# Seven tiles of the first expert table multiplied with all tokens on TensorE, their later choices not gathered

**Trace summary.** The page is one execution under the profiler, slowest core; times in us unless marked ns, Lnnn a source line. Parts: engine busy times, 40 slices in busy tenths (PEclk is TensorE's granted clock), DMA queues, the critical chain, the costliest instruction groups (busy, mean ns, idle before and its releaser), DMA issues.

```text
span 464.4 us, 4873 instructions; the slowest of 8 cores (461.6 to 464.4 us)
## 1 busy us (share of the span) xinstructions
PE 283.6 (61%) x1740; PEld 118.9 (26%) x1740; DVE 156.9 (34%) x339; ACT 57.7 (12%) x98; POOL 68.2 (15%) x76
## 2 busy tenths in 40 slices
PE   0499879656956566557547657324305476698674
PEld 0396344111822122101013225123102122132011
DVE  0323111000401000000020074779999899940001
ACT  3421210000001000200000003006022150001000
POOL 2100000000000000000000012334413243457100
PEclk9999899999975655565657567557655597979657
DMA  7999999999999999999999999999999999999991
GB/s 215 334 339 346 337 339 346 343 308 338 344 345 341 350 347 316 334 339 346 344 344 342 344 310 339 339 341 335 349 343 343 320 342 329 337 339 341 335 316 64
DMA packets 22639, 152.13 MB, mean 328 GB/s; under 512 B 3768, under 2 KB 4024, under 8 KB 4156
## 3 DMA queue, kind: packets, MB, share of 16 engines
q1 hardware_dynamic: 13104, 94.51, 60.2%
q0 software_dynamic: 9216, 56.86, 36.2%
q10 hardware_dynamic: 296, 0.45, 0.4%
HBM read 161.80 MB, written 0.26 MB: 349 GB/s over the span
## 4 chain that ended last, share of the span: by engine, by line
SPq 34%; DMA 23%; issue 14%; DVE 13%; PE 12%; ACT 1%; DVEq 1%; POOL 0%; POOLq 0%; ACTq 0%
SPq L261 34%; DMA ring<-weights 15%; DMA ring<-expert_v,v_idx 6%; DVE xnT L925 5%; PE ps L362 3%; DVE x_nat L933 3%; DMA x_nat<-x_window 2%; PE ps L327 2%; PE ps L577 2%; PE ps L352 1%; PE ps L479 1%; PE ps L525 1%; ACT x_nat L601 0%; PE ps L342 0%; PE ps L369 0%
## 5 line engine op out<-in xcount | busy, mean ns | idle before, releaser
L327 PE MATMUL ps<-ring,xnT 128*32 128x256 f32 (+1 forms) x512 | 67.3, 552 | 32.2 <-DMA ring<-weights 32.2
L925 DVE SCALAR_TENSOR_TENSOR xnT<-ring,ps 128x2048 f32<-128x2048 f32 x32 | 71.3, 2283 | 0.2 <-DVE x_nat L916 0.2
L299 POOL DMA_INDIRECT ring<-expert_u,idx x32 | 30.2, 943 | 208.7 <-DVE idx L885 151.7
L577 PE MATMUL ps<-ring,x_nat 128*32 128x512 f32 x256 | 40.8, 750 | 16.1 <-DMA ring<-expert_v,v_idx 15.1
L327 PEld LDWEIGHTS ps<-ring,xnT 128*32 128x32 f32 (+1 forms) x512 | 23.9, 139 | 75.3 <-issue 72.6
L455 PE MATMUL ps<-ring,mixT 128*32 128x512 f32 x128 | 29.1, 996 | 19.5 <-DMA ring<-weights 17.9
L308 POOL DMA_INDIRECT ring<-expert_v,v_idx x32 | 32.4, 1013 | 35.8 <-DVE xnT L925 22.7
L327 PE MATMUL ps<-ring,work 128*32 128x256 f32 x256 | 24.0, 521 | 15.0 <-DMA ring<-weights 15.0
L533 PE MATMUL ps<-work,rows 128*128 128x512 f32 x8 | 6.6, 1004 | 23.4 <-DVE x_nat L969 23.4
L577 PEld LDWEIGHTS ps<-ring,x_nat 128*32 128x32 f32 x256 | 7.6, 119 | 47.8 <-issue 47.7
L479 PE MATMUL ps<-ident_twice,x_nat 128*128 128x128 f32 x64 | 11.4, 356 | 11.4 <-DVE idx L885 11.4
(11 more groups left out here) (249 smaller groups left out, 284.9 us busy)
## 6 DMA issues: line engine op xcount, KB each, us to landing
ring<-weights SPq DMA_DIRECT2D x88, 1024.0 KB, 33.5
x_nat<-x_window SPq DMA_DIRECT2D x2, 1024.0 KB, 9.8
ring<-expert_u,idx POOLq DMA_INDIRECT x32, 18.8
ring<-expert_v,v_idx POOLq DMA_INDIRECT x32, 17.7
smalls<-small ACTq DMA_DIRECT2D x1, 297.5 KB, 8.4
out<-work SPq DMA_DIRECT2D x1, 128.0 KB, 1.7
out<-work ACTq DMA_DIRECT2D x1, 128.0 KB, 1.8
sxT<-gains ACTq DMA_DIRECT2D x1, 18.0 KB
```

What stands on the lines that cost most here:

```text
L299: pool.indirect_dma_start(ring[:, slot(n), :], None, expert_u, bass.IndirectOffsetOnAxis(ap=idx[:, g, k:k + 1], axis=0))\
L327: last = nc.tensor.matmul(ps[g * rows_of:(g + 1) * rows_of, bank, 0:width], lhs(k, g), w[:, kk * 1024 + g * width:kk * 1024 + (g + 1) * wi ...
L577: last = nc.tensor.matmul(ps[b * OWN:(b + 1) * OWN, 4, :], spread[:, g, k, :], v[:, b * BLOCK:(b + 1) * BLOCK], start=False, stop=g == 1 a ...
L925: nc.vector.scalar_tensor_tensor(out=products[k % 2], in0=u, scalar=1.0, in1=x_rep, op0=ALU.mult, op1=ALU.mult, accum_out=dots[:, g, k:k + ...
```

**Starting point.**

| what | us |
|---|---|
| time, median of 3 runs (470.47 to 473.21) | 472.15 |
| span of the profiled execution, slowest core (core 5) | 464.4 |
| spans of the 8 cores | 461.6 to 464.4 |
| PE, DVE, ACT, POOL busy | 283.6, 156.9, 57.7, 68.2 |
| DVE idle in the windows 370 to 400 us | 0.1 |
| L925, 32 dot products of 2048 columns, mean | 2.28 |
| weights, 88 transfers, median from issue to landing | 33.5 |
| first table, 32 gathers, median from issue to landing | 18.8 |

**Task.**

```python
def peer_ffn(xn, w_query, sub_keys_1, sub_keys_2, expert_u, expert_v):   # t = 256 tokens, d = 2048
    q = (xf @ w_query).reshape(t, 8, 256)                # 8 heads, the same two key tables for all
    s1, s2 = q1 @ sub_keys_1.T, q2 @ sub_keys_2.T        # 128 keys each
    cand = top16(s1)[:, :, None] + top16(s2)[:, None]    # 256 pairs
    sc, idx = top16(cand)                                # 16 experts of 16,384 for each token and head
    gate = softmax(sc)
    act = gelu(einsum('td,thkd->thk', xb, expert_u[idx]))      # rows of 2048 float32, 8 KB
    return einsum('thk,thkd->td', gate * act, expert_v[idx])
# ahead of it: RMS norm, input projections, gated convolution | mLSTM, output projection, residual
# behind it: residual and final RMS norm
```

**Change tried.** The first seven tiles of the first half go to TensorE instead of VectorE. Each is transposed, in quarters of 512 columns, ScalarE copies the quarter back over the tile in the ring, and TensorE multiplies it with all 32 tokens of the core (`multiply_tiles`, `copy_tiles`). VectorE picks each partition's own product (`own_products`). A choice of a later tile (nine of the first half, sixteen of the second) whose expert stands in those seven takes the product of its token from the partition that holds it, up to four a partition and half (`spare_shared`, `find_old`, `name_hosts`, `pick`, `fetch`, `take_fetched`, `make_whole`), and its row isn't gathered: the index becomes one beyond the table. The slots of the seven tiles come free when TensorE has multiplied them. The order of work on TensorE, ScalarE and VectorE changes as the diff shows; scratch buffers and semaphores are left out of it.

```diff
@@ -50,7 +50,14 @@
 SLOTS = 16
 IN_FLIGHT = 5
 SHARES = 4
-NAMED_BANKS = ((4, 7, 6, 4), (4, 7, 5, 6))
+
+BY_TOKEN = 7
+BY_ROW = TOPK - BY_TOKEN
+TURN_BANKS = (7, 6)
+TOKEN_BANK = 4
+PRODUCT_BANK = 5
+FETCH_BANKS = ((4, 5), (7, 6))
+NAMED_BANKS = ((4, 7, 6, 4), (7, 6, 7, 6))
 COUNT_BANK = 6
 PARTNER_BANKS = (7, 5)
 SPREAD_BANKS = (5, 7)
...
@@ -244,8 +281,10 @@
                 eng.wait_ge(tile_used, before + 1)
                 return
             m = before - WEIGHT_TILES
-            if m < 2 * TOPK:
-                eng.wait_ge(dotted, m + 1)
+            if m < BY_TOKEN:
+                eng.wait_ge(multiplied, m + 1)
+            elif m < 2 * TOPK:
+                eng.wait_ge(dotted, m + 1 - BY_TOKEN)
             else:
                 eng.wait_ge(summed, m - 2 * TOPK + 1)
...
@@ -290,16 +330,18 @@
                 for g in range(2):
                     for k in range(TOPK):
-                        if k % HALF == 0:
-                            pool.wait_ge(idx_ready, 2 * g + k // HALF + 1)
+                        if g == 0 and k == 0:
+                            pool.wait_ge(idx_ready, 1)
+                        elif k == (BY_TOKEN, 0)[g]:
+                            pool.wait_ge(spared, g + 1)
                         n = u_tile(g, k)
                         free_slot(pool, n)
                         if g == 0 and k >= IN_FLIGHT:
                             wait_landed(pool, u_tile(0, k - IN_FLIGHT))
                         pool.indirect_dma_start(
                             ring[:, slot(n), :], None, expert_u,
-                            bass.IndirectOffsetOnAxis(ap=idx[:, g, k:k + 1], axis=0))\
-                            .then_inc(gathered[slot(n)], 16)
+                            bass.IndirectOffsetOnAxis(ap=idx[:, g, k:k + 1], axis=0),
+                            bounds_check=last_expert, oob_is_err=False).then_inc(gathered[slot(n)], 16)
                 for g in range(2):
                     pool.wait_ge(v_idx_ready, g + 1)
                     for k in range(TOPK):
...
@@ -475,6 +517,8 @@
                     pe.wait_ge(idx_ready, 2 * g + i // 2 + 1)
                     if g == 0 and i == 3:
                         pe.wait_ge(names_copied, 1)
+                    if g == 1 and i >= 2:
+                        pe.wait_ge(names_copied, 4 + i - 1)
                     for k in range(4):
                         last = nc.tensor.matmul(ps[:, NAMED_BANKS[g][i], k * P:(k + 1) * P],
                                                 idx_f[:, g, 4 * i + k:4 * i + k + 1].broadcast_to([P, P]), ident,
@@ -505,12 +549,83 @@
                     last.then_inc(s_done, 1)
+                def turn_quarter(i, j):
+
+                    done = 4 * i + j
+                    if done >= 2:
+                        pe.wait_ge(turn_copied, done - 1)
+                    u = ring[:, slot(u_tile(0, i)), :]
+                    for b in range(4):
+                        last = nc.tensor.transpose(ps[:, TURN_BANKS[j % 2], b * P:(b + 1) * P],
+                                                   u[:, (4 * j + b) * P:(4 * j + b + 1) * P], ident)
+                    last.then_inc(tile_turned, 1)
+
+                def multiply_quarter(i, j):
+
+                    pe.wait_ge(turn_copied, 4 * i + j + 1)
+                    u = ring[:, slot(u_tile(0, i)), :]
+                    for b in range(4):
+                        last = nc.tensor.matmul(ps[b * OWN:(b + 1) * OWN, TOKEN_BANK, i % 2 * P:(i % 2 + 1) * P],
+                                                xn2T[:, b, j * OWN:(j + 1) * OWN], u[:, (4 * j + b) * P:(4 * j + b + 1) * P],
+                                                start=j == 0, stop=j == 3, skip_group_check=True)
+                    if j == 3:
+                        last.then_inc(multiplied, 1)
+
+                def by_row(i):
+
+                    pe.wait_ge(token_copied, i + 1)
+                    nc.tensor.matmul(ps[:, PRODUCT_BANK, i * OWN:(i + 1) * OWN], by_token[:, i % 2, :], same_token[:, 0:OWN],
+                                     start=True, stop=True).then_inc(product_done, 1)
+
+                def multiply_tiles(first, end):
+
+                    for i in range(first, end):
+                        wait_landed(pe, u_tile(0, i))
+                        if i >= 2:
+                            pe.wait_ge(token_copied, i - 1)
+                        for j in range(4):
+                            turn_quarter(i, j)
+                            if j == 1 and i > first:
+                                by_row(i - 1)
+                            if j:
+                                multiply_quarter(i, j - 1)
+                        multiply_quarter(i, 3)
+                    by_row(end - 1)
+
                 pe.wait_ge(names_copied, 4)
                 pe.wait_ge(s_copied, 2)
+                multiply_tiles(0, 3)
                 for i in range(4):
                     name_quarter(1, i)
-
-                pe.wait_ge(names_copied, 5)
+                pe.wait_ge(names_copied, 8)
+                multiply_tiles(3, BY_TOKEN)
+
+                def name_hosts(i, hosts):
+
+                    pe.wait_ge(turn_copied, 4 * BY_TOKEN)
+                    for q in range(SHARES):
+                        last = nc.tensor.matmul(ps[:, TURN_BANKS[i], q * P:(q + 1) * P], hosts[:, 1, q:q + 1].broadcast_to([P, P]),
+                                                ident, start=True, stop=True)
+                    last.then_inc(hosts_named, 1)
+
+                def fetch(i):
+
+                    pe.wait_ge(picks_ready, i + 1)
+                    for q in range(SHARES):
+                        at = q % 2 * BY_TOKEN * OWN
+                        last = nc.tensor.matmul(ps[:, FETCH_BANKS[i][q // 2], at:at + BY_TOKEN * OWN], picks[:, q, :], known,
+                                                start=True, stop=True)
+                    last.then_inc(fetch_done, 1)
+
+                name_hosts(0, share_f[0])
+                pe.wait_ge(spared, 2)
+                name_hosts(1, old_f)
+                pe.wait_ge(known_copied, 1)
+                pe.wait_ge(products_read, 1)
+                fetch(0)
+                fetch(1)
+
+                pe.wait_ge(fetch_read, 1)
                 nc.tensor.matmul(ps[:, 4, :], ident, x1, start=True, stop=False, skip_group_check=True)
                 def main_part(g, start, stop):
...
@@ -660,6 +775,27 @@
                         nc.scalar.activation(named[g][:, i * BLOCK:(i + 1) * BLOCK], ps[:, NAMED_BANKS[g][i], :], ACT.Copy)\
                             .then_inc(names_copied, 1)
+                def copy_tiles(first, end):
+
+                    for i in range(first, end):
+                        for j in range(4):
+                            act.wait_ge(tile_turned, 4 * i + j + 1)
+                            nc.scalar.activation(ring[:, slot(u_tile(0, i)), j * BLOCK:(j + 1) * BLOCK],
+                                                 ps[:, TURN_BANKS[j % 2], :], ACT.Copy).then_inc(turn_copied, 1)
+                        act.wait_ge(multiplied, i + 1)
+                        if i >= 2:
+                            act.wait_ge(product_done, i - 1)
+                        nc.scalar.activation(by_token[:, i % 2, :], ps[:, TOKEN_BANK, i % 2 * P:(i % 2 + 1) * P], ACT.Copy)\
+                            .then_inc(token_copied, 1)
+
+                def pick(i):
+
+                    act.wait_ge(hosts_named, i + 1)
+                    nc.scalar.activation(picks, ps[:, TURN_BANKS[i], :].rearrange("p (r m) -> p r m", m=P), ACT.Abs,
+                                         bias=own_index_of_partition).then_inc(picks_apart, 1)
+                    act.wait_ge(picks_apart, i + 1)
+                    nc.scalar.activation(picks, picks, ACT.Relu, scale=-1.0, bias=ONES[:, 0:1]).then_inc(picks_ready, 1)
+
                 def routes(i):
                     act.wait_ge(shares_found, (1, 3, 3)[i])
@@ -680,15 +816,24 @@
                     act.wait_ge(s_done, g + 1)
                     nc.scalar.activation(scores[:, :, :].rearrange("p s n -> p (s n)"), ps[:, 7 - g, 0:2 * NK], ACT.Copy)\
                         .then_inc(s_copied, 1)
+                    if g == 1:
+                        copy_tiles(0, 3)
                     act.wait_ge(soft_in, g + 1)
                     nc.scalar.activation(gate[:, g, :], gate[:, g, :], ACT.Exp).then_inc(soft_out, 1)
                     if g == 0:
                         copy_names(0)
                 copy_names(1)
+                copy_tiles(3, BY_TOKEN)
+                act.wait_ge(product_done, BY_TOKEN)
+                nc.scalar.activation(known, ps[:, PRODUCT_BANK, 0:BY_TOKEN * OWN], ACT.Copy).then_inc(known_copied, 1)
+                pick(0)
+                act.wait_ge(fetch_done, 1)
+                pick(1)
+                act.wait_ge(spared, 2)
                 routes(0)
                 routes(1)
                 for g in range(2):
-                    act.wait_ge(dotted, TOPK * (g + 1))
```

(135 more changed lines are left out.)

**Estimate beforehand.** The prediction took full DMA engines as the bound, VectorE's index chain as second limit. Slack 8.5 minus 5 saved minus 6 late left a 2.5 us hole; -5 + 2.5 gave some -2.5 us: 469.5 us, range 463 to 477.

**After the run.** Run time went up by 2.2%.

The change makes the kernel slower: 483.43 us (median of 4 runs, 481.91 to 485.36) against 472.68 us for the kernel before beside it (470.47 to 475.4), a ratio of 1.0223, 95% interval 1.0176 to 1.0269, or +10.5 us (8.3 to 12.7). Two of the four runs are slow ones (one die over 1% longer at a lower clock); the two fast ones, 482.65 and 484.21 us, have the same median, and the ratio goes by them.

The account below looks back on a forecast made before the run.

Parts of the forecast that it names:

- Bytes left out: Gathers of the first table's last 25 tiles: about 250 rows, 2.0 MB or 6 us, not gathered; perhaps 5 us kept.
- Work of VectorE: VectorE loses seven dot products, 15.5 us, and gains two searches and some 40 small operations, about 13 us in all.
- TensorE's 4.5 us a tile: Transposes, narrow products and ScalarE's copies for the seven tiles: some 4.5 us a tile, an estimate, 32 us for seven.
- fetched products near 347 us: Products fetched for choices that share an expert with the first seven tiles were to come near 347 us.
- First set of indices 5 to 7 us late: First half's dots, and both sets of second-table indices after them, were expected 5 to 7 us late.
- the swap of unused rows: Count and swap of unused rows, formerly covered by four dots, were to stand bare; no size of their own given.
- Slack of 8.5 us: Indices of the last sixteen gathers: issued from 411 us, last landing 454 us, bytes 34.5 us, so some 8.5 us slack.
- The sum: Whole kernel: 5 us saved against a 2.5 us hole in the DMA stream, some -2.5 us in all.
- The way to the other side: Slower case: TensorE at lower clock, 7 us a tile, products 15 us late, transfers run dry, 478 us; slower 0.25.

**Why the prediction was wrong.**

**The main cause of the measured outcome.** The change makes VectorE wait for the seven tiles on TensorE, in a stage at whose end the indices of the second table are known; that stage became 10.5 us longer (67.9 to 78.4 us, means of the cores) although VectorE's own work in it fell from 62.0 to 59.1 us. The indices came 8.9 us late, the gathers behind them had only 2.8 us of slack, and the DMA engines, which had been full to the end, ran dry (194 GB/s in the worst slice). Two runs show it from both sides: with only one quarter of each tile multiplied, all else as changed, the loss shrank from 2.2% to 0.55%; and the kernel before, with nothing added but 9.5 us of idle work of VectorE at that place, became 7.2 us slower with holes in the same place, and as late as the changed kernel in the mean of the cores (194.2 and 194.3 us from the first gather to the end, 186.1 before).

**Bytes left out, forecast 2.0 MB and 5 us kept.** The bytes came about (1.7 MB on core 0, some 210 rows), the 5 us did not: with every row gathered again the changed kernel took the same time (ratio 1.0232 against 1.0223 of the kernel before). Transfers saved in a stream that then has holes were worth nothing measurable here.

**Work of VectorE, forecast 15.5 us off and 13 us on.** The direction was right and the sum a little too small: VectorE's work fell by 4.3 us over the whole kernel (156.9 to 152.5 us, means of the cores), 2.9 us of it in the stage. Seven dot products of 2.28 us are 16.0 us off, so 11.7 us came on. The two searches of 912 columns took 1.10 us each.

**TensorE's 4.5 us a tile, and fetched products near 347 us.** Both came near. At the full clock tiles follow each other every 4.65 us. On core 0 some tiles fell into stretches at the lower level: eight transposes took 1.94 us (granted clock 0.50 in 300 to 310 us, 1.2 GHz) and 1.09 us at 2.4 GHz, and the tiles took up to 6.8 us. The forecast 347 us was meant in the time of the kernel before, 71 us after its first gather; the fetched products could be read 71.6 us after it on core 0. What the forecast did not price is VectorE standing idle until then: on core 0 it had run out of work at 345.3 us and waited 6.1 us for the own products, 7.4 to 8.5 us on the other cores of that die and 2.9 to 3.4 us on die 1. The granted clock fits that difference: between 330 and 340 us it was 0.66 to 0.83 on the cores of die 0 and 1.00 on those of die 1.

**First set of indices 5 to 7 us late.** They were 8.9 us late (100.6 against 91.7 us from the first gather on), 10.3 to 11.8 us on the slower die, and the slowest core sets the time. The term was undersized: against 4.5 us less work up to these indices stand 13.4 us more of idle time of VectorE, of which the wait for the own products is 2.9 to 8.5 us and that for the swap of unused rows, which was forecast to stand bare but not priced, 1.9 to 3.2 us.

**Slack of 8.5 us: this step failed.** The slack is how late the indices of the last sixteen gathers may come without cost. The prediction took half of the second table's bytes, 11.65 MB, divided them by 338 GB/s, got 34.5 us, and took the rest of the 43 us up to the last landing for slack. Holding up only those indices by 9.4 us in the kernel before cost 6.6 us, so the slack was 2.8 us (1.2 to 4.4). Where nothing or next to nothing was queued ahead of them, these gathers still took 41 to 45 us from their first issue to their last packet: 41.0 to 44.7 us by core in the kernel held up, 42.3 to 45.1 us in the changed one, against 42.5 to 47.0 us in the kernel before. (The 43 us were read from the landing of the fourteenth of the sixteen; the last packet came after 46 us on that core. That error made the slack look smaller, not larger.)

Three things make the working miss, by the packets of the kernel held up. The sixteen gathers move 12.2 to 12.8 MB and not 11.65. The queue held only 1.2 to 1.7 MB of earlier gathers when their indices came in the kernel before, which is 3.5 to 5 us at 338 GB/s. And a stream that has run dry does not restart at its full rate: the first packet comes 1.9 to 2.1 us after the start of the first gather on the cores whose queue was empty, only 0.1 to 0.6 MB move in the first 4 us, and core 0 has 202 GB/s in the first 8 us and 296 in the next 8. By these figures the restart costs some 3 us, an estimate, and what is left of the 3.5 to 5 us is the small slack that was measured. The spacing of GpSimd's issues is not the limit: sixteen gathers go out within 20 us. The Trainium skill, page "DMA: Bandwidth & Descriptors", section "Anatomy of one DMA — SWDGE (gpsimd) path", gives a fixed part of about 2.0 us, setup and completion together, to such a transfer beside its bytes. The trace has 1.9 to 2.1 us at the start alone; no run here measures the part behind the last byte.

**The sum.** In the terms of the prediction: 0 for the bytes instead of -5; 8.9 us of lateness in the mean and up to 11.8 on the slower die instead of 6; 2.8 us of slack instead of 8.5. That gives +6 to +9 us where -2.5 was forecast, and +10.5 (8.3 to 12.7) was measured. The slack is the term that decides: with 8.5 us of it even the lateness that came would have cost 0.4 to 3.3 us. What the sum leaves, 1.5 to 4.5 us, lies within or near the uncertainty of the measured time; where it comes from is not shown. The way to the other side that the prediction named, slow tiles and transfers that run dry at 478 us, had the right ending and not the right cause: the tiles took 4.65 to 6.8 us, the products were not 15 us late, and the transfers ran dry because the slack was smaller.

**What to carry to other kernels.**

When the DMA engines are full to the end and an index list releases the last transfers, measure the slack of that list by holding it up in the kernel at hand (four idle operations do it), before anything upstream is changed; bytes over mean rate gave 8.5 us here where 2.8 were measured. Moving work from the engine that ends the chain to another relieves it only if the other's result is there in time: compare the length of the stage and the idle time in it, not the busy times. A wait filled by reordering can come back one link further on, when the other engine waits for the very operation that was put off.

**What the runs showed of the hardware.**

The rate after an empty stretch (kernel before with the second half's indices held up, core 0): 12 GB/s in the 8 us in which the queues were empty, 202 in the next 8, 296, then 304 and 342; the first packet came 2.0 us after the start of the first gather. The two dies of one program were unlike in the same stage of the changed kernel: between 330 and 340 us the granted clock was 0.66 to 0.83 on die 0 and 1.00 on die 1, and the stage ended about 4 us later on die 0, counted from the first gather (means 102.6 and 98.6 us). Eight float32 transposes of 128x128 took 1.94 us at a granted clock of 0.50 and 1.09 us at 1.00. The kernel before itself took 466.5 us in one set of runs and 472.7 and 473.2 us in two others, with the first gather 5 to 7 us later in the slower ones, before any of the changed work; only kernels run beside each other can be compared.
